# A hybrid diffusion layer: where VectorE finishes a head's output, and how the post-norm scale rows are written

### What is the reference?

```python
def post(x, y, mod, i, g, res_w):
    return x + res_w * mod[3 * i + 2] * rmsnorm(y, g)
...
def gdn_chunked(q, k, v, beta, g, h0):
    ...
    sol = lax.linalg.triangular_solve(a_mat, rhs, left_side=True, lower=True, unit_diagonal=True)
    v_t, w = sol[..., :dv], sol[..., dv:]
    ...
    def step(h, xc):
        qg_c, pqk_c, vt_c, w_c, kd_c, gl_c = xc
        u = vt_c - jnp.einsum('bhck,bhkv->bhcv', w_c, h)
        o = jnp.einsum('bhck,bhkv->bhcv', qg_c, h) + jnp.einsum('bhcm,bhmv->bhcv', pqk_c, u)
        h = h * gl_c[..., None, None] + jnp.einsum('bhck,bhcv->bhkv', kd_c, u)
        return h, o
...
def mixer_output(o, z, f, g_onorm, w_out):
    b, hh, l, dv = o.shape
    o = o.transpose(0, 2, 1, 3)
    zz = z.reshape(b, l, hh, dv).astype(jnp.float32)
    gd = (rmsnorm(o, g_onorm) * jax.nn.silu(zz)).reshape(b, l, GDN_W).astype(z.dtype)
    ...
    return jnp.concatenate([gd, fr], axis=-1) @ w_out
```

### What was edited?

VectorE's function `output` is split in `output_root` (the first `o_out`) and `output_gate` (the second); with `output_lo` they stood together ahead of `level_Y(m, 0)` and now stand after `scan_u(b, 1)` in level 0, ahead of `level_Y(m, 2)` and ahead of `level_Y(m, 3)`. ScalarE's rounding copy `out_hi` moves behind `transposed(a)`. The tail iteration keeps its order. Each pair of post-norm scales is transposed on TensorE into bank 7, copied by ScalarE to 32 partitions x 128 elements and written with one DMA, instead of two DMAs from 128 partitions x 16 elements; the second pair is computed and written after the first block's norm instead of before the heads and near the end.

```diff
@@ -390,6 +391,7 @@
         v_ok, v_dv, v_hi, xn_ok = sem("v_ok"), sem("v_dv"), sem("v_hi"), sem("xn_ok")
         sq_ok, x_ok, rdiag_ok = sem("sq_ok"), sem("x_ok"), sem("rdiag_ok")
         row_out, gr_ok = sem("row_out"), sem("gr_ok")
+        post_ok, row_T, row_ok = sem("post_ok"), sem("row_T"), sem("row_ok")
         coef_ok, y_scaled, ln_ok, acc3_zero = sem("coef_ok"), sem("y_scaled"), sem("ln_ok"), sem("acc3_zero")
         silu_ok, h_ok, h_hi, h_split, down_tile, down_added = (
             sem("silu_ok"), sem("h_ok"), sem("h_hi"), sem("h_split"), sem("down_tile"), sem("down_added"))
@@ -556,19 +558,18 @@
             pool.sem_inc(in_copied, 2)
             pool.sem_inc(mod_ok, 1)
 
-            def gain_out(n, s, coefs_done):
-
-                pool.wait_ge(coef_ok, coefs_done)
-                pool.dma_start(gain_rows[n].rearrange("(k p) -> p k", p=P), post_g[:, s, :],
-                               allow_slow_non_contiguous=True).then_inc(row_out, 16)
+            def gain_out(pair):
+
+                pool.wait_ge(row_ok, pair + 1)
+                pool.dma_start(gain_rows[2 * pair:2 * pair + 2].rearrange("n (k p) -> (n k) p", p=P), row_sb[:])\
+                    .then_inc(row_out, 16)
 
             def gain_in(n, dst):
 
-                pool.wait_ge(row_out, 16 * max(2, n + 1))
+                pool.wait_ge(row_out, 16 * (n // 2 + 1))
                 pool.dma_start(dst, gain_rows[n:n + 1, :].to_broadcast([P, D])).then_inc(gr_ok, 16)
 
-            gain_out(0, 0, 4)
-            gain_out(1, 1, 4)
+            gain_out(0)
             pool.wait_ge(units_done, PART_SLOTS + 2 * S_KV.weight - 8)
             gain_in(0, gr[:, 0, :])
             gain_in(1, gr[:, 1, :])
@@ -576,6 +577,7 @@
                 src = (ctx if t < 2 else x)[0, (t % 2) * P:(t % 2 + 1) * P, :]
                 pool.dma_start(x_again[:, t, :], src).then_inc(x_re, 16)
 
+            gain_out(1)
             pool.wait_ge(mod_ok, 16)
             pool.dma_start(masks4[:].rearrange("p n c -> p (n c)"), const2[:, 0:N_FULL * P]).then_inc(masks_in, 16)
             pool.wait_ge(ab_sem["gexp"], 1)
@@ -594,12 +596,10 @@
             pool.wait_ge(ab_sem["abT_ok"], 4)
             for h in range(HEADS):
                 strict_beta(Head(pool, h))
-            gain_out(2, 1, 6)
             pool.wait_ge(hs["qk_mm"], HEADS)
             gain_in(2, gr_mid[:])
             pool.wait_ge(y_scaled, YS_AT[2])
             nc.gpsimd.memset(acc3[:], 0.0).then_inc(acc3_zero, 1)
-            gain_out(3, 1, 7)
             gain_in(3, gr[:, 0, :])
 
 
@@ -701,11 +701,12 @@
                     decays(a)
                 if was:
                     out_root(was)
-                    out_hi(was)
                 if m:
                     query_decays(m)
                 if a:
                     transposed(a)
+                if was:
+                    out_hi(was)
                 if m:
                     values(m, 0)
                     gamma_rows(m)
@@ -750,6 +751,13 @@
                 act.wait_ge(units_done, unit + 1 + 2 * len(seg.at) * i)
                 nc.scalar.activation(parts[:, unit % PART_SLOTS, 0, :], raw[:, slot, b * UNIT:(b + 1) * UNIT],
                                      ACT.Copy).then_inc(hi_ready, 1)
+
+            def post_row(pair):
+
+                act.wait_ge(row_T, pair + 1)
+                if pair:
+                    act.wait_ge(row_out, 16 * pair)
+                nc.scalar.activation(row_sb[:], ps[0:32, 7, 0:P], ACT.Copy).then_inc(row_ok, 1)
 
             def square(n, src, column):
 
@@ -790,6 +798,8 @@
                         nc.scalar.activation(silu_g[:, :, 0:N], gate_in, ACT.Silu).then_inc(silu_ok, 1)
                         if sums is not None and s == 1:
                             nc.scalar.preload_act_table_set("natural_log_exp_and_others")
+                    if sums is not None and sums[0] == 0 and u == 5:
+                        post_row(0)
                     if row is not None and u == 20:
                         act.wait_ge(mod_mm, row - 1)
                         act.wait_ge(mod_ok, row + 7)
@@ -972,6 +982,8 @@
                     u = 4 * pr + uu
                     if (n < len(PROJ) - 1 or uu < 2) and not (n == 0 and uu < 2):
                         split_hi(seg, i, u // 2 + 1, u % 2)
+                    if (n, uu) == (2, 1):
+                        post_row(1)
                     if (n, uu) in ((8, 1), (8, 3), (9, 2), (11, 1)):
                         gates_act(act, ((8, 1), (8, 3), (9, 2), (11, 1)).index((n, uu)))
                     v = 4 * (n - Z_PAIRS) + uu
@@ -1036,6 +1048,7 @@
                 nc.vector.tensor_tensor(ab_e, ab_ln, ab_w, ALU.mult).then_inc(A["ab_b"], 1)
             if part == 5:
                 dve.wait_ge(A["abT"], 1)
+                dve.wait_ge(row_out, 32)
                 for n in range(2):
                     tr = ps[:, 7, 256 * n:256 * n + 256].rearrange("p (s a h) -> p a h s", a=4, h=HEADS)
                     for half in range(2):
@@ -1168,11 +1181,13 @@
                                                    sc_all[:, K_LASTF + d, b.h, c_:c_ + 1], ps[:, B_S0 + d, 0:P],
                                                    ALU.mult, ALU.add).then_inc(hs["st_ok"], 1)
 
-            def output(b):
+            def output_root(b):
                 b.wait("oss_inv")
                 b.last("o_hi")
                 nc.vector.scalar_tensor_tensor(o_out[:], ps[:, B_O, 0:SEQ], onorm[:, 0:1], r_o[:],
                                                ALU.mult, ALU.mult).then_inc(hs["o_n1"], 1)
+
+            def output_gate(b):
                 b.wait("o_n1")
                 nc.vector.tensor_tensor(o_out[:], o_out[:], qzf[:, HEADS + b.h, :], ALU.mult)\
                     .then_inc(hs["o_n2"], 1)
@@ -1197,7 +1212,8 @@
                     b.wait("vt_ok")
                 if i == HEADS:
                     scan_state(b, 0)
-                    output(was)
+                    output_root(was)
+                    output_gate(was)
                     output_lo(was)
                     for s in range(1, STEPS):
                         scan_u(b, s)
@@ -1206,7 +1222,8 @@
                         if s < STEPS - 1:
                             scan_state(b, s)
                         split_out(s + 2)
-                    output(b)
+                    output_root(b)
+                    output_gate(b)
                     output_lo(b)
                     continue
                 if a:
@@ -1222,13 +1239,11 @@
                     dve.wait_ge(pz_ok, 1)
                     dve.wait_ge(c2_in, 16)
                     continue
+                level_Y(m, 0)
+                if b:
+                    scan_u(b, 1)
                 if was:
-                    output(was)
-                    output_lo(was)
-
-                level_Y(m, 0)
-                if b:
-                    scan_u(b, 1)
+                    output_root(was)
                 token_k(m, 0, 0)
                 token_k(m, 0, 1)
                 level_S(m, 0)
@@ -1262,6 +1279,8 @@
                 query_gates(m)
                 if b:
                     scan_u(b, 5)
+                if was:
+                    output_lo(was)
 
                 level_Y(m, 3)
                 if b:
@@ -1475,14 +1494,15 @@
                 dve.wait_ge(xT_ok, k + 1)
                 nc.vector.tensor_copy(xt[:, k, :], ps[:, k % 4, :]).then_inc(xt_ok, 1)
 
-            def coefs(r):
-
-                for s in range(1 if r else 0, 2):
-                    nc.vector.scalar_tensor_tensor(post_g[:, s, :], modT[:, 3 * r + 2, s, :], (0.5, 1.0, 0.5)[r],
-                                                   vecT[:, V_GPOST + r, :], ALU.mult, ALU.mult).then_inc(coef_ok, 1)
-                    if r < 2:
-                        nc.vector.scalar_tensor_tensor(pre_a[:, s, :], modT[:, 3 * r + 4, s, :], 1.0,
-                                                       vecT[:, V_GPRE + r + 1, :], ALU.add, ALU.mult).then_inc(coef_ok, 1)
+            def post_coefs(at, r, s):
+
+                nc.vector.scalar_tensor_tensor(post_g[:, at, :], modT[:, 3 * r + 2, s, :], (0.5, 1.0, 0.5)[r],
+                                               vecT[:, V_GPOST + r, :], ALU.mult, ALU.mult).then_inc(post_ok, 1)
+
+            def pre_coefs(r, s):
+
+                nc.vector.scalar_tensor_tensor(pre_a[:, s, :], modT[:, 3 * r + 1, s, :], 1.0,
+                                               vecT[:, V_GPRE + r, :], ALU.add, ALU.mult).then_inc(coef_ok, 1)
 
             def v_of(k):
                 dve.wait_ge(xt_ok, k + 1)
@@ -1518,7 +1538,9 @@
                     ffn_round(S_A1, i, 2 * i + 1 + half, TOK, h_parts, acc, i + 2, j0=12 * half, per=1, k0=8 * half)
             with dve.Fori(0, S_A2.iters - 1) as i:
                 ffn_round(S_A2, i, i + 7, TOK, h_parts, acc, i + 5, per=2)
-            coefs(0)
+            for s in range(2):
+                post_coefs(s, 0, s)
+                pre_coefs(1, s)
```

(27 more changed lines are left out.)

### What did one profiled run look like?

How to read it: one execution, slowest core, us unless ns; L and a number is a source line. 1 busy time by engine, 2 the same in 40 slices (tenths; PEclk the granted TensorE clock), 3 DMA queues, 4 the chain that set the end, 5 groups by cost and what they waited for, 6 DMA issues and landing times. The chain is left out here.

```text
span 3137.9 us, 44120 instructions
## 1 busy us (share of the span) xinstructions
PE 3018.2 (96%) x18262; PEld 2492.7 (79%) x18262; DVE 1801.8 (57%) x1977; ACT 965.7 (31%) x1211; POOL 22.6 (1%) x27
## 2 busy tenths in 40 slices
PE   5899999999999999998979999999998999999998
PEld 3588888888888888887868898777777888888887
DVE  3337565675555656555665464666655665565666
ACT  3222222222212122221343345222234433343433
POOL 0000000000000000000000000000000000000000
PEclk9999999999999999999989999999999999999999
DMA  8835444454544657567723353000154555555554
GB/s 316 294 104 189 146 162 148 152 196 136 171 151 148 247 189 274 198 217 177 287 63 94 108 164 105 2 2 2 64 171 143 183 192 187 187 183 191 182 193 135
DMA packets 305077, 506.05 MB, mean 161 GB/s; under 512 B 8253, under 2 KB 227909, under 8 KB 289061
## 3 DMA queue, kind: packets, MB, share of 16 engines
q1 hardware_dynamic: 302624, 494.73, 47.3%
q0 software_dynamic: 1472, 8.85, 0.8%
q10 hardware_dynamic: 836, 0.33, 0.0%
HBM read 501.75 MB, written 2.13 MB: 161 GB/s over the span
## 5 line engine op out<-in xcount | busy, mean ns | idle before, releaser
L1959 PE MATMUL ps<-xn,parts 128*128 128x512 f32 (+1 forms) x9008 | 1796.2, 361 | 16.4 <-DVE parts L1311 13.8
L1959 PEld LDWEIGHTS ps<-xn,parts 128*128 128x128 f32 x9008 | 1521.5, 189 | 290.1 <-issue 18.3
L1311 DVE TENSOR_TENSOR parts<-raw,parts 128x1024 fp32r<-128x1024 f32 x642 | 767.7, 1221 | 448.8 <-ACT parts L751 448.5
L751 ACT ACTIVATE parts<-raw 128x1024 fp32r<-128x1024 f32 x642 | 664.1, 1055 | 1114.6 <-PE ps L1959 889.6
L1959 PE MATMUL ps<-parts,h_parts 128*128 128x512 f32 x3168 | 729.5, 390 | 1.6 <-DVE h_f L1339 1.5
L1959 PEld LDWEIGHTS ps<-parts,h_parts 128*128 128x128 f32 x3168 | 591.5, 188 | 135.2 <-issue 6.1
L1327 DVE SCALAR_TENSOR_TENSOR macc<-raw,cs,macc 128x2048 f32<-128x2048 f32 x150 | 348.1, 2346 | 0.0
L1421 DVE TENSOR_TENSOR acc<-acc,ps 128x512 f32<-128x512 f32 x160 | 110.0, 687 | 212.4 <-PE ps L1959 212.4
L774 ACT ACTIVATE h_parts<-h_f 128x512 fp32r<-128x512 f32 (+1 forms) x42 | 35.1, 837 | 351.6 <-DVE h_f L1386 351.6
L1386 DVE TENSOR_TENSOR h_f<-silu_g,ps 128x1024 f32<-128x1024 f32 x20 | 24.4, 1222 | 140.5 <-PE ps L1959 140.5
L1959 PE MATMUL ps<-parts,xn 128*128 128x512 f32 x384 | 91.7, 394 | 0.0
(11 more groups left out here) (220 smaller groups left out, 1257.1 us busy)
## 6 DMA issues: line engine op xcount, KB each, us to landing
raw<-in_w_mod SPq DMA_DIRECT2D x144, 1024.0 KB, 5.4
raw<-in_w_gate SPq DMA_DIRECT2D x88, 1024.0 KB, 5.1
raw<-in_w_up SPq DMA_DIRECT2D x88, 1024.0 KB, 5.1
raw<-in_w_down SPq DMA_DIRECT2D x88, 1024.0 KB, 5.1
raw<-in_w_in SPq DMA_DIRECT2D x41, 1024.0 KB, 5.3
raw<-in_w_out SPq DMA_DIRECT2D x16, 1024.0 KB, 5.1
gr<-gain_rows POOLq DMA_DIRECT2D x3, 1024.0 KB, 7.6
x_in<-in_ctx SPq DMA_DIRECT2D x2, 1024.0 KB, 6.8
```

Of the source, the lines that this page charges most:

```text
L751: nc.scalar.activation(parts[:, unit % PART_SLOTS, 0, :], raw[:, slot, b * UNIT:(b + 1) * UNIT], ACT.Copy).then_inc(hi_ready, 1)
L1311: nc.vector.tensor_tensor(parts[:, pslot, 1, :], raw[:, slot, b * UNIT:(b + 1) * UNIT], parts[:, pslot, 0, :].bitcast(F32), ALU.subtract)\
L1959: return nc.tensor.matmul(o, lhsT, rhs, start=start, stop=stop)
```

### How long did it take before?

| | us |
|---|---|
| median of 3 runs | 3143.63 |
| lowest and highest | 3140.58, 3143.86 |
| the profiled execution's own time | 3139.69 |
| span of the profile | 3137.9 |
| TensorE matmuls busy (PE) | 3018.2 (96%) |
| TensorE weight loads busy (PEld) | 2492.7 (79%) |
| VectorE busy (DVE) | 1801.8 (57%) |
| ScalarE busy (ACT) | 965.7 (31%) |
| GpSimd busy (POOL) | 22.6 (1%) |

### What did the forecast say?

TensorE, busy for 96% of the span, was taken to set the time. Waits of 10.5 us go, about 3 us come back and the scale rows give nothing: 7.5 to 8 us gained, 3135.5 us, between 3130 and 3143.

### Faster or slower?

New time over old: 0.9896, so faster.

| | before | after |
|---|---|---|
| median us (4 runs each, one chip) | 3142.11 | 3108.05 |
| lowest and highest us | 3134.81, 3143.86 | 3106.24, 3109.68 |
| ratio, 95% interval | | 0.9896 [0.9879, 0.9913] |
| profiled execution, span us | 3137.9 | 3104.4 |
| mean granted TensorE clock | 0.983 | 0.991 |

The kernel is 34 us faster. The marks say where: 12.3 us are gained before the post-norm of the first block, 3.3 us from there to the heads, 17.4 us in the heads (294.1 us between first and last `g_Y`, 276.7 after), and 0.5 us behind them.

What follows compares the result with a forecast made beforehand.

Steps and rivals of the forecast that it cites:

- the writes of the scale rows are off the path: Scale rows: GpSimd issues four writes of about 1.2 us each, TensorE nowhere waits for their readers; this part gains nothing.
- The wait for the masked Y: Heads, level 0: masking Y ahead of the o_out operations removes six TensorE waits of up to 2.1 us, 10.5 us together.
- What the three operations cost in their later places: Heads: first o_out operation (0.48 us) delays level 0, the other two cost 0.1 to 0.3 us an iteration; about 3 us.
- The feared slower case: Heads: all three operations (1.87 us) precede an awaited masking, ScalarE's rounding delays value tiles; near 3150 us, slower's chance 0.05.

### Why was the prediction wrong?

It said 3135.5 us, between 3130 and 3143, with 7.5 to 8 us from the heads and nothing from the scale rows. It came to 3108.05 us.

**The step that failed: that the writes of the scale rows are off the path.** The argument was that nothing on TensorE waits for these rows. But while the writes were under way the weights came slowly. Each write was 8 KB in 2048 pieces of 4 bytes, and two of them issued at 1428 us held all transfers to 25 GB/s for 15 us (337 GB/s after), until TensorE had used up the weights already split and stood still for 10.6 us; the granted clock was 0.86 in the 11 us behind that, and the first block ended 12.3 us later. These 12.3 us are the largest single part of the 33.5 us between the two profiles. That the small pieces are the cause is shown by the kernel before with pieces of 64 bytes and nothing else changed: 3120.26 us against 3136.39. (That run's gain of 16 us has some 3 us more in it, which come with the clock; see below.) The profile before gave the sign: an idle time of 10.62 us ahead of a weight product, booked on a VectorE split, that began 20 us after the writes. It was among the waits and was not followed back to the transfer.

The Trainium skill says in "DMA: Bandwidth & Descriptors", section "Why small descriptors are slow (HBM only)", that every piece carries a fixed 32 bytes of descriptor data besides its own. By that figure, 32 and 4 bytes for each, the 4096 pieces of the two writes are some 0.15 MB, an estimate, or under 0.5 us at the 337 GB/s measured after. The trace has 15 us with the engines 94% busy at 25 GB/s, so these 32 bytes alone do not explain the hold-up; how long a 4-byte piece takes no run here shows.

**The wait for the masked Y: right, and its price mis-sized.** Masking Y first takes away the waits of up to 2.1 us, as argued. What the three operations cost in their later places was taken as 0.5 us an iteration, 3 us in all, though its own terms, 0.48 us and 0.1 to 0.3 us, add up to more. A full iteration with no stretch of half clock in it goes from 39.15 us to 37.23: of 2.09 us 1.92 stay gained and 0.17 come back. Over all heads the order is worth some 10.2 us (the 17.4 us gained there less the 6.6 and 0.6 us below), where 7.5 to 8 were forecast. The feared slower case did not come: the waits behind the transposition, the scan's u and the state grew from 3.6 to 6.9 us over all heads.

**What the sum left out: the clock.** In the profile before, three of the 2.1 us waits are each followed by some 7 us at half the clock (1.2 instead of 2.4 GHz), which makes those iterations 41.1 instead of 39.15 us, and the wait of 1.5 us by a shorter stretch, which costs some 0.8 us more (37.1 us, against 36.4 with the same wait and no such stretch in another profile of the old order); after the change there is none between the first and the last masking of the heads (granted clock 1.00, before 0.96). That is 6.6 us of this pair of profiles. With additional products on TensorE that filled most of the 2.1 us waits the stretches were gone from the trace, but the kernel took 3135.16 us against 3136.39, a ratio of 0.9996 [0.9987, 1.0006]: that the standing still brought the clock down rests on the traces alone. How much it costs differs with the execution (0 to 2 us an iteration in the profiles of the old order). On a second chip the whole change brought 23.6 us instead of 34.1, and the old order's profiles there have less of it; the kernel before was not profiled there, so this account of the difference is argued and not shown.

**What the sum did not have: the two parts touch.** The third write in 4-byte pieces was issued in the middle of the heads. With the new order and the old writes TensorE stopped for 1.7 us some 7 us after it, and 14 us at 0.52 of the clock followed; with that one write in 64-byte pieces the heads' part was 8.1 us shorter (276.7 instead of 284.8 us). In the kernel before, the same stop was 0.8 us.

Together, over the 33.5 us between the two profiles: 12.3 us for the first two writes; in the heads (294.1 us before, 276.7 after) some 10.2 us for the order, 6.6 us for the clock and 0.6 us for the third write's stop; 3.3 us between the post-norm and the heads and 0.5 us at the end. So even with the scale rows at nothing the heads' 17.4 us would have ended near 3125 us, below the range: the clock and the price of the moved operations failed beside the writes.

The 3.3 us go with the clock as well: the 10 us from 1820 us and the 12 us from 1948 us were granted 0.83 and 0.72 before; after, the 10 us at the first place (from 1807 us) were granted 1.00, and 10 us around the second (from 1935 us) 0.83, as that dip was shorter. In a second profile of the changed kernel both dips were there again and the stretch took 428.3 us, as long as before (427.5), against 424.2 in the first. Whether the change has a hand in it stays open: all four profiles with the first two writes in 4-byte pieces took 427.5 or 427.6 us for this stretch, and of the four without, three took 423.7 to 425.0.

### What carries over to other kernels?

An idle time on the bottleneck engine has to be followed back, from each engine to the one that it waited for in turn, to the first that was late by itself: here it was booked on VectorE and came from DMA. Ask of every small transfer not only who waits for it, but what streams past it: count its pieces, and if bytes moved fall while the DMA engines stay busy, enlarge the pieces: two writes of 8 KB kept out some 4.7 MB of transfers here (an estimate: 312 GB/s less for 15 us). In a loop closed between two engines, the operations that nobody waits for belong behind the one that the other engine waits for, and a wait of 2 us on TensorE may cost the clock as well.

### What did the runs show of the hardware?

- Two writes of 8 KB from SBUF to HBM in pieces of 4 bytes held back a weight stream on another queue: 1 MB transfers issued just after them took 24.0 and 25.3 us to land, against 5.0 to 7.5 us in the changed kernel. In pieces of 64 bytes they did not: 341 GB/s from 1435 to 1450 us. Two views of DMA, 1430 to 1455 us (queue: packets, MB, share of 16 engines), before and then after:

```profile
q1 hardware_dynamic: 1042, 2.03, 98.0%
q0 software_dynamic: 96, 0.02, 1.4%
```

```profile
q1 hardware_dynamic: 3351, 7.90, 88.1%
q0 software_dynamic: 32, 0.02, 0.3%
```

  The queue of the small pieces shows 1.4%, the weights' own queue 98.0% with a quarter of the bytes: the blame stands on the victim.
- The third such write, in the heads, was followed 7 to 9 us later by a stop of TensorE of 0.8 to 1.7 us, with nothing that the profile shows it to wait for, in three of three profiles; with no such write there, in none of five. In the 10 us from 1 us after that write, in the new order of the heads, the instruction queue moved nothing with 4-byte pieces and one packet with 64-byte pieces. The Trainium skill says in "Runtime: NRT & Kernel Launch", section "Instruction fetch mechanics", that each engine's sequencer fetches its instructions over a DMA queue of its own, in blocks of 16 KiB. The page of the profile before agrees on the blocks for one of its two instruction queues, 117 packets and 1.92 MB, 16.4 KB each; the other has 28 packets and 0.22 MB, about 8 KB each.
- After waits of 2.1 us in otherwise dense work the granted clock fell to half for some 3 to 7 us in some iterations and not in others of the same kernel: the 10 us windows around the wait were granted 0.66 in three iterations before and 1.00 in the next. In the changed kernel, where the longest wait between the first and the last masking was 0.9 us, it did not fall there.
